# Twelve order tables of a hybrid decoder block laid out differently

### What does this kernel compute?

```python
D_MODEL, BATCH, SEQ, D_RNN = 1024, 8, 4096, 1024
RNN_BLOCKS, CONV_W, LRU_C = 16, 4, 8.0
N_Q_HEADS, N_KV_HEADS, HEAD_DIM, WINDOW, BLOCK = 16, 4, 64, 128, 128

h = rms_norm(x, pre_norm_g)
rnn_x, rnn_gate, q, k, v, attn_gate, merge_logits = split(h @ w_in)   # 1024 -> 6656
c = causal_depthwise_conv(rnn_x, conv_w, conv_b)
# RG-LRU: r, i = sigmoid(block-diagonal gates of c); log_a = -8 r softplus(-lam)
# u = sqrt(1 - a*a) * (i * c);  y[t] = a[t] * y[t-1] + u[t]
br_rnn = (rg_lru(c, ...) * silu(rnn_gate)) @ w_rnn_out
# 16 query heads over 4 kv heads, window of 128 keys, ALiBi, one sink per head
br_attn = (sliding_window_sink_attention(q, k, v, sinks) * silu(attn_gate)) @ w_attn_out
g_rnn, g_attn = split(sigmoid(merge_logits + b_gate))
out = (g_rnn * br_rnn + g_attn * br_attn) @ w_out
x = x + rms_norm(out, post_norm_g)
```

### Which lines change?

Every one of the twelve tables (first, repeated and last, for TensorE, ScalarE, VectorE and GpSimd) gets a new order. The words are the same ones, so the instructions, the tiles and the semaphores are the same; the program recomputes from the TensorE table which bank each tile takes, which ring slot each weight piece takes and which counts the waits use. Nothing outside the tables is edited. The four repeated tables are shown whole, of TensorE's first and last one the opening and the closing lines.

```diff
 FIRST_TENSOR = """
-    Ft0 LX0 LX1 Ft1 LX2 LD0 Ft2 Ft3 LX3 K0 RX0 LX0+ Q0 Q1 RX1 S0 RG0 Q2 Q3 T0 K1 S1 LX1+ GA0 RG1 RX2 S2 V0 V1 S3 S4 Q4 T1 LX2+ GA1
-    AG0 PV0 RX3 T2 S5 AG1 T3 LX3+ ML0 PV1 Ft0+ AG2 Q5 YT0 RX4 S6 T4 Q6 S7 Q7 T5 LX0++ T6 GA2 Ft1+ S8 AG3 PV2 RG2 RX5 YT1 S9 T7 S10
...
+    Ft0 Ft1 Ft2 Ft3 LD0 LX0 LX1 LX2 LX3 K0 LX0+ RX0 RX1 RG0 Q0 Q1 LX1+ RG1 S0 Q2 Q3 T0 K1 GA0 RX2 S1 S2 V0 T1 GA1 S3 V1 Q4 AG0 S4
+    Ft0+ PV0 AG1 T2 LX2+ LX3+ S5 T3 RX3 ML0 PV1 AG2 Ft1+ AG3 S6 Q5 S7 RX4 LX0++ RX5 T4 S8 Q6 T5 T6 Q7 GA2 PV2 YT0 YT1 RG2 RG3 S9
...
 TENSOR = """
-    T13- O7-- RG6- PV6- K0 Q0 Q1 RX0 T14- K1 S0 Q2 T15- RX1 YT5- LX1+ Q3 PV7- RG7- S1 ML1- V0 YT6- S2 T0 GA0 ST0-- AG0 YT7- S3 T1 Q4
-    AG1 RX2 Q5 V1 S4 T2 LR3-- AG2 T3 MO0- ST1-- GA1 S5 AG3 PV0 RX3 RG0 ML2- RG1 MO1- T4 Q6 LX2+ MO2- PV1 RX4 S6 LR0- ML3- T5 RG2 GA2
-    YT0 S7 RX5 T6 Q7 MO3- S8 GA3 PV2 RG3 ST2-- ML4- S9 LX3+ MO4- ML5- YT1 ML6- ST3-- LR1- T7 MO5- GA4 S10 T8 RX6 PV3 ML7- S11 RX7
-    AG4 RG4 RG5 T9 Ft0+ S12 AG5 GA5 PV4 MO6- T10 YT2 S13 AG6 YT3 LR2- Ft1+ AG7 YT4 MO7- ML0 GA6 O0- Ft2+ GA7 LX0++ S14 O1- O2- T11
-    Ft3+ O3- PV5 O4- T12 O5- S15 O6-
+    T13- O7-- K0 Q0 RG6- PV6- Q1 Q2 Q3 S0 T14- T15- RX0 RX1 K1 YT5- PV7- RG7- S1 ML1- YT6- T0 S2 V0 V1 AG0 LR3-- Q4 GA0 S3 YT7- RX2
+    AG1 T1 S4 T2 MO0- Q5 GA1 T3 S5 AG2 AG3 LX1+ PV0 RX3 S6 ML2- RG0 ST0-- RG1 MO1- PV1 MO2- RX4 ML3- T4 S7 GA2 Q6 Q7 RG2 RX5 T5 T6
+    S8 YT0 YT1 ST1-- ST2-- ST3-- GA3 PV2 LR0- LX2+ ML4- LX3+ RG3 MO3- T7 S9 MO4- ML5- ML6- GA4 MO5- S10 RX6 ML7- PV3 T8 T9 Ft0+
+    LX0++ Ft1+ S11 RX7 RG4 RG5 GA5 MO6- AG4 LR1- LR2- PV4 YT2 S12 T10 AG5 AG6 AG7 Ft2+ S13 MO7- YT3 YT4 ML0 GA6 GA7 O0- T11 O1- O2-
+    Ft3+ S14 O3- O4- PV5 O5- S15 O6- T12
 """.split()
...
 LAST_TENSOR = """
...
-    GA7 PV6 YT5 T14 ML0 O4- ST1- T15 O5- PV7 YT6 O6- ML1 O7- YT7 MO0 MO1 ML2 MO2 MO3 ML3 ML4 ML5 LR1 ST2- ML6 MO4 MO5 MO6 ML7 MO7
-    LR2 ST3- O0 O1 ST0 O2 O3 O4 LR3 O5 ST1 ST2 O6 ST3 O7
...
+    YT4 YT5 O4- T15 ST0- O5- O6- PV7 O7- ST1- YT6 ML1 YT7 ML2 LR2- LR3- LR0 MO0 MO1 MO2 ST2- ML3 LR1 ML4 ST3- ML5 MO3 MO4 MO5 ML6
+    MO6 LR2 LR3 ML7 ST0 MO7 ST1 ST2 O0 O1 O2 O3 O4 O5 O6 O7 ST3
 """.split()
...
 SCALAR = """
-    CB0 S1 YT6- V0 AG0 GA0 S2 S3 AG1 RX2 YT7- Q4 CB1 V1 Q5 AG2 GA1 S4 AG3 RG0 ML2- RX3 Fq0+ RS0 RG1 Q6 S5 CB2 RX4 Fq1+ S6 ML3- RG2
-    CB3 YT0 GA2 RX5 S7 Q7 GA3 ML4- RG3 RS1 ML5- S8 CB4 ML6- YT1 RX6 GA4 S9 S10 ML7- CB5 AG4 S11 RG4 RX7 RG5 Ft0+ CB6 Fq2+ AG5 GA5
-    YT2 AG6 RS2 AG7 YT3 Ft1+ Fq3+ S12 YT4 ML0 CB7 GA6 O0- Ft2+ GA7 O1- O2- S13 O3- Ft3+ O4- O5- S14 O6- RS3 O7- RG6 K0+ Q0+ RX0+ Q1+
-    S15 Q2+ K1+ RX1+ S0+ Q3+ RG7 YT5 ML1
+    YT6- S1 CB0 V0 V1 AG0 S2 Q4 GA0 RX2 AG1 CB1 YT7- S3 Fq0+ Q5 GA1 S4 AG2 AG3 RS0 RX3 RG0 CB2 RG1 ML2- S5 S6 RX4 CB3 ML3- GA2 RG2
+    Q6 Q7 RX5 YT0 YT1 Fq1+ GA3 S7 S8 RG3 ML4- RS1 CB4 S9 ML5- ML6- GA4 CB5 RX6 ML7- S10 Fq2+ Fq3+ Ft0+ Ft1+ RX7 S11 RG4 RG5 GA5 AG4
+    CB6 YT2 AG5 AG6 RS2 AG7 CB7 Ft2+ S12 YT3 YT4 ML0 GA6 O0- GA7 O1- S13 Ft3+ O2- O3- O4- O5- O6- O7- RS3 S14 K0+ RG6 Q0+ Q1+ S15
+    Q2+ Q3+ RX0+ RX1+ YT5 S0+ RG7 K1+ ML1
 """.split()
...
 VECTOR = """
-    S14- T11- O1-- O2-- O3-- OB0-- O4-- T12- PV5- T13- O5-- OB1-- GA6- O6-- GA7- O7-- S15- PV6- RG6- RY6- S0 T14- T15- PV7- CV0 S1
-    RG7- S2 T0 RY7- S3 AG0 T1 CV1 AG1 S4 T2 AG2 T3 GA0 MO0- S5 OB2-- PV0 AG3 CV2 GA1 RG0 CV3 RG1 Fh0+ MO1- T4 MO2- PV1 S6 RY0 T5 RG2
-    RY1 GA2 S7 T6 MO3- S8 PV2 OB3-- CV4 S9 RG3 GA3 Fh1+ MO4- CV5 RY2 T7 MO5- S10 RY3 PV3 T8 GA4 S11 CV6 RG4 RG5 AG4 T9 S12 Fh2+ AG5
-    GA5 MO6- PV4 AG6 T10 CV7 AG7 MO7- RY4 S13 RY5 O0- Fh3+
+    T11- S14- O1-- O2-- OB0-- O3-- O4-- O5-- PV5- T12- T13- OB1-- O6-- O7-- S15- RG6- GA6- PV6- GA7- S0 T14- T15- RY6- S1 RG7- PV7-
+    CV0 S2 RY7- T0 AG0 CV1 S3 GA0 OB2-- T1 S4 T2 AG1 MO0- S5 T3 GA1 PV0 AG2 AG3 CV2 RG0 RG1 S6 MO1- MO2- PV1 CV3 T4 RY0 RY1 GA2 S7
+    RG2 T5 T6 OB3-- S8 Fh0+ PV2 CV4 Fh1+ RG3 MO3- MO4- GA3 S9 T7 CV5 RY2 RY3 MO5- GA4 S10 PV3 S11 T8 T9 CV6 RG4 Fh2+ RG5 GA5 MO6-
+    AG4 S12 PV4 T10 CV7 AG5 AG6 AG7 MO7- RY4 RY5 S13 Fh3+ O0-
 """.split()
...
 GPSIMD = """
-    RX5- CV5- RS1- MO4-- MO5-- GA4- RX6- C30-- CV6- C31-- Fq2 RX7- GA5- CV7- C32-- MO6-- C33-- C34-- RS2- Fq3 MO7-- GA6- KP0- C35--
-    O1-- C36-- GA7- O3-- RS3- O5-- RX0 KP1- C37-- VP0- CV0 GA0 O7-- RX1 CV1 GA1 RX2 MO0- CV2 CV3 RX3 Fq0+ RS0 MO1- GA2 MO2- RX4 CV4
-    MO3- Fq1+ GA3
+    RX5- CV5- RS1- MO4-- MO5-- GA4- RX6- C30-- C31-- CV6- RX7- Fq2 GA5- C32-- C33-- CV7- RS2- MO6-- C34-- Fq3 C35-- MO7-- GA6-
+    C36-- O1-- O3-- KP0- GA7- C37-- RS3- O5-- O7-- KP1- CV0 VP0- RX0 RX1 CV1 GA0 GA1 Fq0+ CV2 MO0- RS0 RX2 RX3 MO1- CV3 MO2- CV4
+    RX4 GA2 Fq1+ GA3 MO3-
 """.split()
...
```

More of the change, by code:

```diff
@@ L60 @@
 FIRST_TENSOR = """
-    Ft0 LX0 LX1 Ft1 LX2 LD0 Ft2 Ft3 LX3 K0 RX0 LX0+ Q0 Q1 RX1 S0 RG0 Q2 Q3 T0 K1 S1 LX1+ GA0 RG1 RX2 S2 V0 V1 S3 S4 Q4 T1 LX2+ GA1
-    AG0 PV0 RX3 T2 S5 AG1 T3 LX3+ ML0 PV1 Ft0+ AG2 Q5 YT0 RX4 S6 T4 Q6 S7 Q7 T5 LX0++ T6 GA2 Ft1+ S8 AG3 PV2 RG2 RX5 YT1 S9 T7 S10
-    GA3 RG3 Ft2+ RX6 ML1 Ft3+ RX7 AG4 K0+ S11 YT2 S12 PV3 T8 AG5 RG4 T9 AG6 GA4 T10 PV4 GA5 T11 S13 AG7 T12 Q0+ S14 K1+ YT3 RG5 S15
-    Q1+ LX1++ PV5 RX0+ AG0+ RX1+ GA6 S0+ AG1+ T13 Q2+ T14 T15 GA7 YT4 Q3+ PV6 PV7 YT5 V0+ RG6 S1+ V1+ AG2+ RG7 YT6 S2+ AG3+ RX2+ Q4+
@@ new lines @@
+    Ft0+ PV0 AG1 T2 LX2+ LX3+ S5 T3 RX3 ML0 PV1 AG2 Ft1+ AG3 S6 Q5 S7 RX4 LX0++ RX5 T4 S8 Q6 T5 T6 Q7 GA2 PV2 YT0 YT1 RG2 RG3 S9
+    S10 Ft2+ GA3 T7 ML1 RX6 RX7 S11 Ft3+ PV3 AG4 AG5 K0+ S12 RG4 T8 T9 AG6 GA4 YT2 S13 PV4 GA5 T10 T11 AG7 T12 Q0+ YT3 S14 Q1+
+    LX1++ RX0+ K1+ PV5 RG5 S15 AG0+ AG1+ T13 Q2+ RX1+ GA6 GA7 S0+ T14 T15 Q3+ YT4 PV6 PV7 YT5 V0+ V1+ S1+ AG2+ AG3+ RG6 T0+ YT6 YT7
+    RG7 RX2+ RG0+ RX3+ T1+ RG1+ S2+ Q4+ Q5+ S3+ GA0+ GA1+ S4+ T2+ MO0 MO1 Q6+ ML2 MO2 T3+ PV0+ S5+ Q7+ RX4+ YT0+ PV1+ ML3 GA2+ MO3
@@ L69 @@
+    T4+ S6+ ML4 RX5+ YT1+ S7+ T5+ ML5 MO4 PV2+ GA3+ S8+ MO5 AG4+ AG5+ S9+ T6+ T7+ AG6+ S10+ LX2++ RG2+ PV3+ AG7+ LX3++ RX6+ ML6 T8+
+    RG3+ S11+ LD1 RX7+ GA4+ MO6 YT2+ YT3+ S12+ GA5+ Ft0++ T9+ ML7 RG4+ S13+ PV4+ MO7 Ft1++ ML0+ RG5+ YT4+ LR0 LR1 Ft2++ T10+ GA6+
+    S14+ O0 T11+ O1 O2 O3 Ft3++ O4 LX0+++ GA7+ O5 PV5+ O6 T12+ LR2 S15+
 """.split()
 TENSOR = """
-    T13- O7-- RG6- PV6- K0 Q0 Q1 RX0 T14- K1 S0 Q2 T15- RX1 YT5- LX1+ Q3 PV7- RG7- S1 ML1- V0 YT6- S2 T0 GA0 ST0-- AG0 YT7- S3 T1 Q4
-    AG1 RX2 Q5 V1 S4 T2 LR3-- AG2 T3 MO0- ST1-- GA1 S5 AG3 PV0 RX3 RG0 ML2- RG1 MO1- T4 Q6 LX2+ MO2- PV1 RX4 S6 LR0- ML3- T5 RG2 GA2
@@ L77 @@
+    S8 YT0 YT1 ST1-- ST2-- ST3-- GA3 PV2 LR0- LX2+ ML4- LX3+ RG3 MO3- T7 S9 MO4- ML5- ML6- GA4 MO5- S10 RX6 ML7- PV3 T8 T9 Ft0+
+    LX0++ Ft1+ S11 RX7 RG4 RG5 GA5 MO6- AG4 LR1- LR2- PV4 YT2 S12 T10 AG5 AG6 AG7 Ft2+ S13 MO7- YT3 YT4 ML0 GA6 GA7 O0- T11 O1- O2-
+    Ft3+ S14 O3- O4- PV5 O5- S15 O6- T12
 """.split()
 LAST_TENSOR = """
-    K0 O7-- RG6- Q0 Q1 T13- ST0-- RX0 T14- RX1 S0 ST1-- K1 PV6- Q2 T15- Q3 YT5- RG7- V0 PV7- S1 ML1- S2 Q4 YT6- V1 Q5 YT7- T0 AG0
-    GA0 S3 T1 AG1 RX2 AG2 S4 GA1 T2 PV0 MO0- AG3 S5 Q6 MO1- RX3 T3 S6 ML2- LR3-- RG0 Q7 PV1 T4 S7 MO2- S8 ST2-- ML3- RG1 T5 ML4- T6
@@ L82 @@
-    T7 MO3- MO4- YT0 PV2 RX4 GA2 YT1 RG2 S9 GA3 ML5- PV3 RX5 YT2 T8 S10 RG3 MO5- ML6- LR0- GA4 RX6 S11 LR1- AG4 MO6- AG5 T9 S12 T10
-    YT3 RX7 PV4 RG4 S13 ML7- GA5 T11 MO7- S14 LR2- T12 AG6 PV5 AG7 ST3-- T13 RG5 GA6 RG6 RG7 O0- LR3- O1- ST0- O2- YT4 O3- LR0 S15
-    GA7 PV6 YT5 T14 ML0 O4- ST1- T15 O5- PV7 YT6 O6- ML1 O7- YT7 MO0 MO1 ML2 MO2 MO3 ML3 ML4 ML5 LR1 ST2- ML6 MO4 MO5 MO6 ML7 MO7
-    LR2 ST3- O0 O1 ST0 O2 O3 O4 LR3 O5 ST1 ST2 O6 ST3 O7
+    O7-- K0 T13- RG6- Q0 Q1 T14- Q2 Q3 ST0-- RX0 RX1 T15- S0 PV6- K1 PV7- YT5- RG7- S1 V0 ST1-- ML1- S2 YT6- Q4 YT7- S3 ST2-- RX2
@@ new lines @@
+    T0 V1 Q5 AG0 T1 AG1 AG2 AG3 GA0 GA1 S4 MO0- PV0 T2 RX3 T3 RG0 RG1 S5 Q6 Q7 ML2- S6 MO1- S7 T4 PV1 MO2- T5 ML3- S8 ML4- T6 MO3-
+    MO4- YT0 PV2 T7 GA2 RX4 RX5 S9 GA3 YT1 ML5- YT2 S10 RG2 RG3 LR3-- LR0- PV3 RX6 MO5- S11 ML6- LR1- GA4 AG4 S12 RX7 T8 T9 AG5
+    MO6- T10 PV4 ML7- YT3 S13 GA5 T11 RG4 MO7- S14 ST3-- T12 AG6 AG7 PV5 T13 RG5 GA6 RG6 RG7 O0- O1- O2- O3- S15 GA7 T14 PV6 ML0
+    YT4 YT5 O4- T15 ST0- O5- O6- PV7 O7- ST1- YT6 ML1 YT7 ML2 LR2- LR3- LR0 MO0 MO1 MO2 ST2- ML3 LR1 ML4 ST3- ML5 MO3 MO4 MO5 ML6
@@ L97 @@
-    S0++ Q3++ RG7+ ML1+
+    Fq0 Fq1 C0 C1 Ft0 Fq2 Fq3 Ft1 C2 Ft2 Ft3 C3 C4 C5 RX0 RX1 Fq0+ K0 Q0 Q1 RG0 RG1 S0 CB0 Q2 Q3 C6 GA0 C7 CB1 RX2 K1 S1 S2 C8 C9
+    V0 V1 GA1 Fq1+ Q4 AG0 S3 Ft0+ CB2 AG1 C10 RX3 S4 C11 C12 S5 ML0 RS0 AG2 AG3 Q5 S6 Ft1+ C13 RX4 RX5 C14 Fq2+ Fq3+ Q6 Q7 GA2 C15
+    S7 RG2 YT0 S8 CB3 S9 YT1 Ft2+ RG3 GA3 ML1 C16 Fq0++ C17 RX6 Ft3+ RS1 AG4 RX7 AG5 C18 S10 CB4 CB5 RG4 K0+ S11 AG6 GA4 YT2 S12
+    GA5 AG7 Q0+ Q1+ RS2 YT3 S13 CB6 RX0+ K1+ RG5 AG0+ CB7 AG1+ S14 S15 RX1+ Q2+ GA6 GA7 Q3+ YT4 C19 S0+ RS3 YT5 AG2+ AG3+ V0+ V1+
@@ new lines @@
+    RG6 RG7 S1+ CB0+ YT6 YT7 C20 RX2+ RX3+ RG0+ CB1+ RG1+ Q4+ Q5+ Fq1++ S2+ GA0+ C21 GA1+ C22 C23 S3+ RS0+ ML2 Q6+ CB2+ C24 C25 Q7+
+    S4+ S5+ RX4+ YT0+ ML3 C26 C27 C28 GA2+ ML4 S6+ RX5+ YT1+ CB3+ C29 ML5 GA3+ CB4+ S7+ RS1+ AG4+ AG5+ C30 S8+ S9+ AG6+ RG2+ S10+
```

(24 more changed lines are left out.)

27 lines of the change are left out of this document (16 added, 11 removed).

### What did one profiled run look like?

How to read it: one execution, slowest core, us unless ns; L and a number is a source line. 1 busy time by engine, 2 the same in 40 slices (tenths; PEclk the granted TensorE clock), 3 DMA queues, 4 the chain that set the end, 5 groups by cost and what they waited for, 6 DMA issues and landing times.

```text
span 1364.5 us, 33875 instructions; the slowest of 8 cores (1345.7 to 1364.5 us)
## 1 busy us (share of the span) xinstructions
PE 1256.0 (92%) x8704; PEld 702.1 (51%) x8704; DVE 1072.6 (79%) x2646; ACT 890.4 (65%) x2122; POOL 452.4 (33%) x615
## 2 busy tenths in 40 slices
...
GB/s 261 260 271 263 171 124 312 276 239 192 188 186 178 159 129 140 177 253 129 149 200 163 155 186 134 177 248 140 114 214 185 156 171 155 132 206 96 142 263 139
DMA packets 69593, 253.51 MB, mean 186 GB/s; under 512 B 7840, under 2 KB 7968, under 8 KB 69408
## 3 DMA queue, kind: packets, MB, share of 16 engines
...
## 4 chain that ended last, share of the span: by engine, by line
PE 77%; DMA 7%; issue 6%; DVE 5%; ACT 3%; POOL 1%; SPq 1%; DVEq 0%; ACTq 0%; POOLq 0%
PE bk L424 50%; PE bk L547 8%; PE bk L433 7%; PE sbk L485 3%; DMA wring<-scr 3%; PE bk L495 2%; DMA xres<-wP 2%; PE bk L458 2%; PE bk L511 2%; DMA xt<-x 1%; PE bk L469 1%; PE bk L521 1%; PE bk L471 1%; PE bk L559 1%; DMA scr<-wring 1%
## 5 line engine op out<-in xcount | busy, mean ns | idle before, releaser
L424 PE MATMUL bk<-hT,wring 128*128 128x512 bf16 x2688 | 625.1, 384 | 27.3 <-DVE TG L789 9.3
L424 PEld LDWEIGHTS bk<-hT,wring 128*128 128x128 bf16 x2688 | 254.9, 99 | 322.9 <-issue 56.2
L699 ACT ACTIVATE probs<-SC,nm 128x129 bf16<-128x129 f32 x512 | 198.9, 398 | 24.0 <-PE bk L424 13.5
L769 DVE SCALAR_TENSOR_TENSOR cacc<-xr,pv,cacc 128x512 f32<-128x512 f32 x192 | 166.4, 867 | 36.8 <-POOL xr L935 15.7
L952 POOL TENSOR_TENSOR e<-At 128x512 f32<-128x512 f32 x64 | 70.3, 1099 | 290.8 <-ACT At L650 290.7
L715 ACT ACTIVATE Mt<-bk,dc 128x512 f32<-128x512 f32 x128 | 83.8, 686 | 103.9 <-PE bk L424 90.6
L836 DVE CUSTOM_DVE_ANT_0 SC<-sbk,dmask_sb,dc 128x128 f32<-128x128 f32 x512 | 149.4, 348 | 0.7 <-DVE sbk L832 0.2
L433 PE MATMUL bk<-wring,hT 128*128 128x256 bf16 x1024 | 125.4, 277 | 5.5 <-ACT At L644 5.5
L547 PE MATMUL bk<-wring,mrg 128*128 128x256 bf16 x1024 | 120.7, 274 | 6.7 <-POOL mrg L972 5.3
L424 PE MATMUL bk<-ygr,wring 128*128 128x512 bf16 x512 | 121.0, 379 | 3.1 <-DMA wring<-scr 2.3
L972 POOL TENSOR_TENSOR mrg<-Mt 128x512 bf16<-128x512 f32 x64 | 86.0, 1345 | 108.0 <-DVE Mt L877 107.6
...
## 6 DMA issues: line engine op xcount, KB each, us to landing
wring<-scr SPq DMA_DIRECT2D x266, 512.0 KB, 5.6
xres<-wP SPq DMA_DIRECT2D x50, 512.0 KB, 10.6
scr<-wring POOLq DMA_DIRECT2D x38, 512.0 KB, 8.9
xt<-x SPq DMA_DIRECT2D x32, 512.0 KB, 5.9
xres<-x SPq DMA_DIRECT2D x32, 512.0 KB, 6.4
out<-xres SPq DMA_DIRECT2D x32, 512.0 KB, 7.9
stgx<-wP SPq DMA_DIRECT2D x26, 512.0 KB, 9.7
gpre<-gbc SPq DMA_DIRECT2D x1, 512.0 KB, 7.2
```

The source lines that it names most:

```text
L424: ins = e.matmul(bank(key)[:], lhsT=ws[:, d, j * 128:(j + 1) * 128], rhs=rhs[:, d, :], start=(d == 0), stop=(d == 7))
L699: e.activation(out=P(H)[:, k, 0:129], in_=SC[s][:, k, :], func=AF.Exp, scale=-1.0, bias=nm[s][:, k:k + 1], accum_out=den[U % 2][:, c:c + 1 ...
L769: ins = e.scalar_tensor_tensor(out=cacc[n % 2][:], in0=xr[n % 2][:, k:k + TC], scalar=pv[:, PV_CW + i * 4 + k:PV_CW + i * 4 + k + 1], in1= ...
```

### How long did it take before?

| | |
|---|---|
| time, median of 3 runs | 1369.35 us (1366.01 to 1372.08) |
| span of the profiled execution, slowest core | 1364.5 us |
| spans of the 8 cores | 1345.7 to 1364.5 us |
| TensorE matmul busy | 1256.0 us (92%) |
| VectorE busy | 1072.6 us (79%) |
| ScalarE busy | 890.4 us (65%) |
| GpSimd busy | 452.4 us (33%) |
| share of TensorE in the chain that ended last | 77% |

### What was predicted before the run?

The prediction took TensorE to bound the kernel once it is going. From 1369 us it subtracted 9 for reload waits and added 6 for clustered small tiles, start and end zero, giving 1366 us, range 1346 to 1388.

### Faster or slower?

Faster: a run takes 2.9% less time than it did.

The changed kernel takes 1328.43 us (median, 1327.05 to 1331.56), the kernel before 1367.68 us in the same comparison: a ratio of 0.9708, 95% interval 0.9673 to 0.9743, so 39 us or 2.9% faster. Executions in which a die showed a clearly lower granted TensorE clock (0.81 to 0.95) are left out of every ratio and time given here.

The account below looks back on a forecast made before the run.

Parts of the forecast that it names:

- start and end: Opening and closing stretches of the whole run: change in time taken as zero, with an uncertainty of some 10 us.
- the wait for the first normed input: Start of the kernel: 26.4 us, claimed to be barely touched by the new tables.
- The reload term: TensorE's waits for weights reread into the ring: 9 of 13 us saved, as V takes the slot K1 frees.
- RX0: Weight ring: RX0 gets more room behind O7; no separate size given.
- The charge for clusters: Small tiles put together use up six banks that VectorE must read: 1 us added per chunk, 8 us in all.
- wider spacing elsewhere: Spacing outside the groups of small tiles: returns about 2 of the 8 us charged.
- The rival built on them: VectorE's order holds TensorE 2.5 us more in each of 8 chunks, giving 1386 us; slower by over 0.5% had 0.33.

### Why was the prediction wrong?

**What was measured.** The kernel went from 1367.68 to 1328.43 us. Slowest core against slowest core and for the same matmuls, 17 us of it were won before the first K of chunk 2, 15 us between there and the first K of chunk 7, 5 us in the rest. The main cause is the order of the words in the first two chunks and in the last one: with only these two parts new and the repeated part old the kernel took 1343.4 us, 22 us less than before, though the cuts between old and new order cost about 6 us by themselves. Most of the rest is the reuse of the weight ring's slots in the repeated part, 9.1 us of waits for reloads there on the slowest core before and none after: with two swaps that narrow it again in the new kernel, 8.4 us came back (1336.8 us), of which 2.5 are a new wait for a bank.

**The step that failed: start and end were set to zero.** The forecast read 29 us of idle time in the first 60 us and 21 us between 180 and 340 us, named the wait for the first normed input as much of it, and left start and end at zero with an uncertainty of 10 us. That wait was indeed untouched (26.4 and 26.6 us), but it lies before 32 us. The 26 us that TensorE idled between 60 and 180 us on the slowest core the forecast did not look at, and there most of the gain was made. TensorE had many waits of 1 to 6 us there for the other engines to read its banks or hand it their results. For core 3 of the kernel before, between 60 and 180 us, the view of TensorE's waits gives (us in total, times, longest):

```profile
PE sbk L485 <- DVE nm L836: 6.1, 10, 1.6
PE bk L433 <- ACT At L644: 5.5, 1, 5.5
PE bk L495 <- ACT hT L620: 2.8, 1, 2.8
PE bk L471 <- DVE sg L808: 2.7, 2, 2.1
PE bk L521 <- ACT Mt L715: 2.2, 1, 2.2
```

and for core 5 of the kernel after

```profile
PE sbk L485 <- DVE nm L836: 6.7, 7, 4.1
PE bk L511 <- ACT qT L671: 3.8, 1, 3.8
PE bk L511 <- DVE PT L848: 2.8, 2, 2.3
PE bk L521 <- DVE TG L789: 1.7, 1, 1.7
```

Not one row is taken away and the rest kept: the waits change their places and are less in all, 25.9 us before and 17.8 after over all rows of this stretch. Time lost against the same matmuls back to back at full clock between 60 and 180 us fell from 35.4 to 22.8 us (medians of the cores), from 180 us to K of chunk 2 from 26.9 to 19.6, after K of chunk 7 from 17.0 to 9.7; in the first 60 us it rose from 23.5 to 26.6. The transfers did not become faster: in the first 120 us both kernels move 260 to 275 GB/s. K of chunk 1 starts at 126.3 us before and 127.3 after, but with AG5, PV3 and S11 of chunk 0 done ahead of it after and not before. Nor is it the clock: the granted clock is 0.89 from 60 to 120 us and 0.97 from 120 to 180 us in both kernels.

**Which word of the start does it stays open.** Moving two conversions back on ScalarE, where it had stood 5.7 and 4.9 us, changed nothing (0.9999), because the wait turned up some 45 us later in another product. Moving two on VectorE behind the read that they held up changed nothing that can be measured (0.9998, interval 0.9959 to 1.0037). The whole order of the first part moves K of chunk 2 by 12 us even with a cut behind it, and these single words do not. That the four tables have to agree with each other is what these runs suggest; no run shows which pairs of words matter.

**The reload term was right in kind and size, and incomplete in detail.** The forecast took 9 of 13 us of reload waits as saved, because V no longer takes the slot that RG7 leaves. In the repeated part 9.1 us of such waits went to nothing on the slowest core (over the whole run 13.0 fell to 5.2, as those of the last part rose from 3.9 to 5.2). But only 5.0 of the 9.1 stood ahead of V; the other 4.1 stood ahead of ML2, which took the slot that AG3 leaves, a pair that had been overlooked. That the figure came out is in part luck. Both pairs had 3.9 us between last and next use while a reload takes about 6. Undoing both brought 8.4 us back, 2.5 of it another wait. RX0, which the forecast named as well, had 9.2 us and did not wait. Overlooked too was that the stall falls on one core of a pair. TensorE's waits of core 5 in the middle of the kernel before, then those of core 4 (us in total, times, longest):

```profile
core 5 of [0, 1, 2, 3, 4, 5, 6, 7], span 1360.6 us
PE bk L458 <- DMA wring<-scr: 4.5, 4, 2.8
PE bk L424 <- DMA wring<-scr: 4.2, 4, 1.7
PE bk L547 <- POOL mrg L972: 2.5, 4, 0.6
```

```profile
core 4 of [0, 1, 2, 3, 4, 5, 6, 7], span 1346.3 us
PE bk L547 <- POOL mrg L972: 2.5, 4, 0.7
PE bk L458 <- DMA wring<-scr: 1.3, 1, 1.3
```

The metric is the slowest core, so what counts is the 8.7 us of core 5 and not the 1.3 us of core 4. In the new kernel neither waits for a reload in that stretch. The wait for GpSimd's merged tile ahead of the last product (L547), 2.5 us on every core, is gone as well, which the forecast did not have. TensorE's waits of core 5 there in the new kernel:

```profile
PE sbk L485 <- issue: 0.3, 2, 0.2
```

**The charge for clusters was wrong.** Small tiles placed next to each other (T5 T6 S8 YT0 YT1 GA3 PV2) were charged 8 us, less 2 for wider spacing elsewhere. In the repeated part of the new kernel no boundary between two phases loses more than 0.5 us up to chunk 6, on the slowest core, and the middle takes 15 us less than before for equal work. VectorE at 84% busy did read the tiles in time. The rival built on them, 2.5 us more in each of 8 chunks, is refuted with it.

**The sum.** The forecast had 3 us less: 9 saved, 6 added, start and end 0. The 9 us came, the 6 us added were 0, and start and end taken as 0 were 17 and 5 us less. In the repeated part 6 us more went than the reloads: 2.6 the wait for the merged tile, some 3 the granted clock of the slowest core before, which was at 1.2 in place of 2.4 GHz for a part of two stretches (0.89 in the mean from 385 to 400 us, 0.86 from 518 to 530 us; the 3 us are an estimate from these two, and no run shows that the order made it), the rest small. Start and end are the largest miss, the clusters the next.
